# Expert weights read with consecutive rows in each partition, in a two-layer decoder trunk

**Profile.** How to read it: one execution, slowest core, us unless ns; L and a number is a source line. 1 busy time by engine, 2 the same in 40 slices (tenths; PEclk the granted TensorE clock), 3 DMA queues, 4 the chain that set the end, 5 groups by cost and what they waited for, 6 DMA issues and landing times.

```text
span 1083.1 us, 14189 instructions
## 1 busy us (share of the span) xinstructions
PE 1009.0 (93%) x5684; PEld 660.0 (61%) x5684; DVE 417.0 (39%) x779; ACT 257.4 (24%) x423; POOL 104.1 (10%) x78
## 2 busy tenths in 40 slices
PE   6999999999999999999989899999976999999984
PEld 5999885699857444443344799589734444444431
DVE  2866663655325222112113676464244122222114
ACT  3544346234301211111111433124201111111100
POOL 4400310120003000000000400040021000000000
PEclk9999999999999999999999999999997999999998
DMA  9946003443619999999999656237392999999991
GB/s 298 370 141 211 1 2 117 156 156 117 233 35 386 370 337 387 387 387 387 387 387 386 238 197 231 78 116 273 125 340 79 361 342 386 387 387 387 387 383 43
DMA packets 140505, 281.00 MB, mean 259 GB/s; under 512 B 4812, under 2 KB 7044, under 8 KB 140452
## 3 DMA queue, kind: packets, MB, share of 16 engines
q1 hardware_dynamic: 138112, 273.72, 69.8%
q10 hardware_dynamic: 2244, 6.38, 1.5%
q0 software_dynamic: 96, 0.14, 0.2%
HBM read 279.18 MB, written 1.05 MB: 259 GB/s over the span
## 4 chain that ended last, share of the span: by engine, by line
PE 77%; DMA 9%; DVE 8%; issue 3%; ACT 3%; POOL 0%; DVEq 0%; POOLq 0%; SPq 0%; ACTq 0%
PE ps L1615 36%; PE ps L1708 18%; PE ps L1716 8%; DMA ring<-in_moe_w_up 7%; PE ps L1728 5%; PE ps L1621 3%; PE ps L2018 2%; DVE ring_low L1486 2%; PE ps L2005 2%; PE ps L1626 2%; DMA ring<-in_ab_w_in 1%; ACT split L1055 1%; ACT arena L870 1%; DVE hn L1465 1%; DVE arena L1162 1%
## 5 line engine op out<-in xcount | busy, mean ns | idle before, releaser
L1615 PE MATMUL ps<-split 128*128 128x256 f32 x1312 | 240.4, 286 | 7.2 <-DVE split L1480 3.3
L1615 PEld LDWEIGHTS ps<-split 128*128 128x128 f32 x1312 | 205.8, 193 | 9.8 <-issue 4.9
L1708 PE MATMUL ps<-ring,hT 128*64 128x512 f32 x640 | 168.1, 593 | 0.3
L1615 PE MATMUL ps<-split,ring_low 128*128 128x256 f32 x496 | 141.2, 285 | 0.0
L1716 PE MATMUL ps<-ring,arena 128*64 128x512 f32 x512 | 114.3, 596 | 14.6 <-ACT arena L870 7.3
L1180 DVE TENSOR_TENSOR arena<-arena,ps 128x512 f32<-128x512 f32 x16 | 11.0, 688 | 301.8 <-PE ps L1708 301.8
L1486 DVE TENSOR_TENSOR ring_low<-ring,split 128x2048 fp32r<-128x2048 f32 (+1 forms) x41 | 96.8, 2366 | 59.1 <-ACT split L1055 59.1
L1708 PE MATMUL ps<-arena,hT 128*64 128x512 f32 x384 | 111.6, 592 | 0.5 <-DMA ring<-in_moe_w_up 0.5
L1708 PEld LDWEIGHTS ps<-ring,hT 128*64 128x64 f32 x640 | 54.6, 137 | 72.3 <-issue 70.0
L1615 PEld LDWEIGHTS ps<-split,ring_low 128*128 128x128 f32 x496 | 95.8, 193 | 0.0
L1055 ACT ACTIVATE split<-ring 128x2048 fp32r<-128x2048 f32 x41 | 77.9, 1908 | 67.6 <-PE ps L1615 55.0
(11 more groups left out here) (265 smaller groups left out, 1058.9 us busy)
## 6 DMA issues: line engine op xcount, KB each, us to landing
ring<-in_moe_w_down SPq DMA_DIRECT2D x64, 1024.0 KB, 14.0
ring<-in_moe_w_up SPq DMA_DIRECT2D x24, 2048.0 KB, 15.8
ring<-in_moe_w_gate SPq DMA_DIRECT2D x32, 1024.0 KB, 14.1
arena<-in_moe_w_gate SPq DMA_DIRECT2D x32, 1024.0 KB, 14.3
ring<-in_xa_w_kv SPq DMA_DIRECT2D x8, 2048.0 KB, 9.1
arena<-in_moe_w_up SPq DMA_DIRECT2D x8, 2048.0 KB, 17.5
ring<-in_ab_w_in SPq DMA_DIRECT2D x6, 2048.0 KB, 18.6
ring<-in_sc_w_in SPq DMA_DIRECT2D x6, 2048.0 KB, 19.5
```

The costliest lines, as they stand in the source:

```text
L1615: ins = M(dst, a, b, start=i == 0, stop=i == len(pairs) - 1)
L1708: ins = M(b[r, :], xgT[:, k, r], w[j][:, k, :], start=k == 0, stop=k == KD - 1)
```

**Old kernel.**

| | before |
|---|---|
| median of three runs | 1084.98 us (1083.8, 1084.98, 1087.44) |
| profiled execution, span | 1083.1 us |
| TensorE matmul busy | 1009.0 us, 93% |
| VectorE busy | 417.0 us, 39% |
| ScalarE busy | 257.4 us, 24% |
| GpSimd busy | 104.1 us, 10% |
| DMA, all queues | 281.00 MB in 140505 packets, mean 259 GB/s |
| of them under 512 B | 4812 |
| chain that ended last | TensorE 77%, DMA 9%, VectorE 8%, ScalarE 3% |

**Task.**

```python
h = layer_norm(DEEPNORM_ALPHA * h + y, ln_g[layer, 1], ln_b[layer, 1])
y = grouped_moe(h, router_w, router_b, moe_w_gate[layer], moe_w_up[layer], moe_w_down[layer])

# grouped_moe, after the routing (top 2 of 16 experts for each token):
for e in range(N_EXPERTS):
    hdn = jax.nn.silu(xt @ w_gate[e]) * (xt @ w_up[e])     # (256,1024) @ (1024,512), twice
    y = y + gates[:, e:e + 1] * (hdn @ w_down[e])          # (256,512) @ (512,1024)
```

**Change tried.** Partition p of a gate or up matrix now holds rows 8p to 8p + 7, which are one run of 16 KB in HBM (8 KB for half a gate matrix). Of a down matrix it holds rows 4p to 4p + 3, and the two loads of a down matrix take rows instead of columns, each partition 8 KB. Runs were 2 KB before.

To match, the layer norm ahead of the experts writes its result with the features permuted (feature 8p + k at column 128k + p), and GpSimd reads it back in the old order. The router's weights are read in the new order too (512 B runs where they were 64 B). Gain and bias of that layer norm, as values of a partition, come from four new small loads, `near`, of 32 B to each partition. The product of silu and up writes its 512 columns permuted. The down product now does rows 0 and 1 of both column halves, and then rows 2 and 3 of both.

```diff
+        near = sb("near", [P, DEPTH, 2, KD])
...
+        hid_in = hid.rearrange("p (k q) -> p q k", k=4)
...
+        def normed_in(s, t):
+            v = hn[:, t, :]
+            return v.rearrange("p (k q) -> p q k", k=KD) if s == 1 else v
...
             def expert_src(l, part, e):
                 w = (moe_w_gate, moe_w_up, moe_w_down)[part]
-                return w[l, e].rearrange("(k p) n -> p k n", p=P)
+                return w[l, e].rearrange("(p k) n -> p k n", p=P)
...
             def load_down(l, p):
-                for half in range(2):
-                    c = slice(half * BANK, (half + 1) * BANK)
+                for part in range(2):
+                    k = slice(2 * part, 2 * part + 2)
...
-                        sp.dma_start(expert_dst(l, 2, j)[:, :, c], expert_src(l, 2, 2 * p + j)[:, :, c]).then_inc(full, 16)
+                        sp.dma_start(expert_dst(l, 2, j)[:, k, :], expert_src(l, 2, 2 * p + j)[:, k, :]).then_inc(full, 16)
...
-                    pool.dma_start(wr[:], router_w.rearrange("(k p) e -> p k e", p=P)).then_inc(vec_in, 16)
+                    pool.dma_start(wr[:], router_w.rearrange("(p k) e -> p k e", p=P)).then_inc(vec_in, 16)
...
-                    link(nc.gpsimd.tensor_tensor(h[:, t, :], hn[:, t, :], gain[:, 0, :], ALU.mult))
+                    link(nc.gpsimd.tensor_tensor(h[:, t, :], normed_in(s, t), gain[:, 0, :], ALU.mult))
...
+            for l in range(DEPTH):
+                for i, w in enumerate((ln_g, ln_b)):
+                    act.dma_start(near[:, l, i, :], w[l, 1].rearrange("(p k) -> p k", k=KD)).then_inc(near_in, 16)
...
-                return par[:, 1, c:c + 1]
+                return near[:, l, 0, k:k + 1] if s == 1 else par[:, 1, c:c + 1]
...
-                    V.tensor_tensor(hid, silu, ps[:, BK["U"], :], ALU.mult).then_inc(ex_dve, 1)
+                    V.tensor_tensor(hid_in, silu, ps[:, BK["U"], :], ALU.mult).then_inc(ex_dve, 1)
...
-                        done(V.tensor_scalar(hn[:, t, :], h[:, t, :], lnm[:, t, 0:1], lnm[:, t, 2:3], ALU.subtract, ALU.mult))
+                        done(V.tensor_scalar(normed_in(s, t), h[:, t, :], lnm[:, t, 0:1], lnm[:, t, 2:3],
+                                             ALU.subtract, ALU.mult))
...
+                    weights(2, p)
                     for half in range(2):
-                        if half:
-                            for j in range(2):
-                                pe.wait_ge(right_full[j], 16 * (p + (l * PAIRS + 1)))
-                        else:
-                            weights(2, p)
                         if not first(p):
                             pe.wait_ge(ex_dve, n_dve(l, f"Y{2 + half}", p - 1))
-                        down_product(l, half).then_inc(ex_pe, 1)
+                        down_product(l, half, range(2))
+                    for j in range(2):
+                        pe.wait_ge(second_full[j], 16 * (p + (l * PAIRS + 1)))
+                    for half in range(2):
+                        down_product(l, half, range(2, 4)).then_inc(ex_pe, 1)
```

More of the change, by code:

```diff
@@ L478, in trunk_kernel @@
         odd_up_full = sem("odd_up_full")
-        right_full = [sem(f"right_full{j}") for j in range(2)]
+        second_full = [sem(f"second_full{j}") for j in range(2)]
         gate_halfway = sem("gate_halfway")
@@ L487, in trunk_kernel @@
         decay_in = sem("decay_in")
+        near_in = sem("near_in")
         stored = sem("stored")
@@ L617, in load_down @@
             def load_down(l, p):
-                for half in range(2):
-                    c = slice(half * BANK, (half + 1) * BANK)
+                for part in range(2):
+                    k = slice(2 * part, 2 * part + 2)
                     for j in range(2):
-                        if first(p) and half == 0:
+                        if first(p) and part == 0:
                             sp.wait_ge(*at(PE, stream[first_expert_slot[l] + 4 + j - RING][1]))
-                        full = right_full[j] if half else slot_full[ring_at(l, 2, j)]
-                        sp.dma_start(expert_dst(l, 2, j)[:, :, c], expert_src(l, 2, 2 * p + j)[:, :, c]).then_inc(full, 16)
+                        full = second_full[j] if part else slot_full[ring_at(l, 2, j)]
+                        sp.dma_start(expert_dst(l, 2, j)[:, k, :], expert_src(l, 2, 2 * p + j)[:, k, :]).then_inc(full, 16)
             def load_next_gate(l, p, odd):
@@ L892, in gain_col @@
                 c = (3 * l + s) * KD + k
-                return par[:, 1, c:c + 1]
+                return near[:, l, 0, k:k + 1] if s == 1 else par[:, 1, c:c + 1]
             def bias_col(l, s, k):
                 c = 48 + (3 * l + s) * KD + k
-                return par[:, 1, c:c + 1]
+                return near[:, l, 1, k:k + 1] if s == 1 else par[:, 1, c:c + 1]
             def psum(step):
@@ L917, in _ @@
                         act.wait_ge(*at(DVE, ("params",)))
+                        if (l, s) == (0, 1):
+                            act.wait_ge(near_in, 32 * DEPTH)
                         for k in range(4):
@@ L1232, in experts @@
                             dve.wait_ge(o["pe"], n_p + 3)
-                            V.tensor_tensor(hid, silu, ps[:, BK["U"], :], ALU.mult).then_inc(o["dve"], 1)
+                            V.tensor_tensor(hid_in, silu, ps[:, BK["U"], :], ALU.mult).then_inc(o["dve"], 1)
                             dve.wait_ge(o["pe"], n_p + 4)
@@ L1297, in _ @@
                         _, l, s, t, g = step
+                        if (l, s) == (0, 1):
+                            dve.wait_ge(near_in, 32 * DEPTH)
                         for k in range(4):
@@ L1709, in up_product, with down_product @@
                 return ins
-            def down_product(l, half):
+            def down_product(l, half, ks=range(4)):
                 b = ps[:, BK[f"O{half}"], :]
-                for k in range(4):
+                for k in ks:
                     for j in range(2):
```

**Forecast.** In the expert phases TensorE (29.23 us a pair) and DMA (32.5 us at 387 GB/s) were taken as close limits, with late weights after six pairs. 1085 - 8 of waiting + 1 of new costs = 1078 us, range 1073 to 1087.

**Effect.** The kernel now needs 0.88% less time.

The changed kernel takes 1075.32 us (median of 1073.15, 1073.45, 1077.18 and 1077.58) where the kernel before takes 1084.6 us in the same comparison: a ratio of 0.9912, 95% interval 0.9886 to 0.9938, so 0.6 to 1.1% faster. The profiled executions have spans of 1075.4 and 1083.1 us.

What follows compares the result with a forecast made beforehand.

Steps and rivals of the forecast that it cites:

- 8 us of waiting gone: Expert phases of both layers: waiting for late weights, about 4 us in a layer, some 8 us in both, goes.
- 1 us of new costs: Small costs outside the expert loads, mainly strided layer norm writes and four small loads: 1 us in the sum.
- late weights of the last two pairs: Expert phase: the load lead lasts six pairs, then weights come late; DMA costs about 4 us in a layer.
- 11 us of faster transfer: Expert loads: at 405 GB/s eight pairs win 11 us, more than the 4 us missing; only the wait can be won.
- the second half of gate: Point in pairs 6 and 7 (533.13 and 565.75): 32.62 us apart, 3.4 us over TensorE's pace.
- longer runs move faster: Expert loads: longer runs raise the rate from 387 to 405 GB/s, so a pair takes 31.1 us, not 32.5.
- a 4 KB load that landed in 4.9 us: The 1 MB load of mem in 4 KB runs: 2.6 us of transfer, or some 400 GB/s.
- costs of the permuted layer norm: Strided writes of the layer norm ahead of the router: perhaps 1 us in both layers.
- strided product of silu and up: Strided writes of the hidden product in the experts: claimed to hide behind scatter and gather.
- four small loads at the start: Four small loads at the kernel's start: cost put at under 1 us.
- strongest way to a slower kernel: Expert loads: 8 to 16 KB runs slow to 370 GB/s, 1.5 us more in each of 16 pairs, about 1109 us; slower 0.15.
- chance of 0.68 for faster: Whole kernel: faster by over 0.3% with 0.68, within 0.3% with 0.17, slower with 0.15.

**Why the prediction was right.**

The main cause of the measured outcome: in each layer's expert phase the weights had come 4.4 us late, since 387 GB/s could not keep up with TensorE, and the longer runs raised the rate to 423 to 428 GB/s. Each phase fell from 231.2 to 226.79 us, 8.73 us of the 9.3 us between the medians and more than the 7.7 us between the profiled spans. 226.79 us is TensorE's own time: leaving out 3.1 MB of weights a layer at the old rate gave the same 226.79 us.

- What was forecast was 1078 us: 8 us of waiting gone, and 1 us of new costs. Measured were 1075.32 us, inside the range of 1073 to 1087.
- That only the late weights of the last two pairs, some 4 us a layer, could be won, and no part of the 11 us of faster transfer beyond them, was right: 4.39 and 4.34 us. It was read from the distance of two product groups, 32.62 us for 29.23. The prediction calls them the second half of gate; they are the up products. It does not say which weights were late: ahead of the up products TensorE waited 0.2 us in layer 0, and 2.2 us for down weights. The total holds all the same.
- That longer runs move faster was right and was the uncertain step. The estimate was 405 GB/s, from a 4 KB load that landed in 4.9 us. Runs of 4 KB in all expert loads measured 409 to 421 GB/s, and the changed kernel 423 to 428. The size was 4 to 5% short, at no cost to the time.
- The costs of the permuted layer norm were put at 1 us in both layers together and came to about 2 us. In layer 1 its strided write, in the chain, took 1.07 us more. In layer 0 the write cost nothing, but GpSimd's read of the permuted result took longer, and a small VectorE subtraction of the routing lasted until GpSimd was done, 1.12 us for 0.19; the way from there to the experts grew by 0.92 us. This wait of VectorE for GpSimd was not foreseen. With long runs and shift taken out, all the rest of the change together cost 0.10 to 0.44%, or 1 to 5 us.
- The strided product of silu and up was to hide, and did: 1048 ns for 688, in no chain. The four small loads at the start were put at under 1 us, and no run isolates them.
- The strongest way to a slower kernel, runs of 8 to 16 KB slowing to 370 GB/s, did not come: the loads moved at 423 to 428 GB/s.
- What the forecast did not see is a second cause in the same diff. The kernel before places its weight buffers 128 B past a multiple of 256 B in the partition (the ring at byte 2176, the second gate buffers at 192384, the second up buffer at 176000). The new tile for gain and bias is 128 B and lies ahead of the arena, so the arena's weight buffers now start at multiples of 256 B. With an unused tile of 128 B there and nothing else, 2 KB loads into the arena moved at 408 GB/s and the phases took 227.7 and 227.5 us. With 256 B they stayed at 387 GB/s and 231.2 us.
- Either cause is enough for most of the gain, so they do not add up. Long runs alone gave 226.8 us, the complete change without the shift gave 226.79 us, the shift alone 227.5 to 227.7 us, and with neither it was 231.1 to 231.3 us. In the changed kernel the runs do the work and the shift adds nothing to the phases.
- The new order of the down loads and of the down product is not what removed the wait: with that order kept and both causes out, the phases took 231.1 and 231.3 us.

The chance of 0.68 for faster rested on one short load of 4 KB runs; the sum rested on the count of late microseconds in the last pairs, and this count is what held the time so closely. Part of the closeness is luck: the new costs were twice those forecast, and the medians differ by 9.3 us where the profiled spans differ by 7.7.

**What to carry to other kernels.**

Where loads run at a flat rate that is just short of TensorE's pace, first sum how late they come at the end of the phase: this, and not the gain in rate, is what faster loads can return. Then look at both costs of a packet, its length and where it starts: here 4 KB runs gave as much time as 16 KB runs, and a start of all weight buffers at a multiple of 256 B gave as much as either, for one unused tile of 128 B. When a diff adds or removes a tile, compare the addresses of all tiles behind it before its effect is put down to its logic, and keep a control run in which the tile alone is added. When an instruction gets slower off the chain, look at what the engines beside it do next: here slower work on GpSimd cost 0.9 us through VectorE.

**What the runs showed of the hardware.**

- The rate of a 2 KB load depended on the start of its destination in the partition: 387 GB/s at 128 B past a multiple of 256 B, 408 to 409 GB/s at a multiple, both flat when all buffers start alike: 387 over 185 us in the kernel before, 408 over 150 us with ring and arena moved. The sources were the same. The Trainium skill, page "DMA: Bandwidth & Descriptors", section "How a descriptor splits into AXI transactions", says of a read that its transactions must start at a multiple of 256 B and that the bytes fetched ahead of a descriptor's start still cost. Here it is the side written to that starts off a multiple, and the direction is the same, at 5%.
- Longer runs to buffers 128 B past a multiple of 256 B: 387 GB/s at 2 KB, 409 to 410 in stretches of 4 KB runs, 422 over 20 us of gate and up loads in 8 and 16 KB runs (434 in the fastest stretch shown). The Trainium skill, same page, section "Why small descriptors are slow (HBM only)", names a fixed overhead for each packet, of about three cycles. By the figures of both sections, with 32 B a cycle and the rule for reads taken to hold for the written side too, an estimate for 2 KB is 64 + 3 cycles at a multiple of 256 B and 68 + 3 at 128 B past it, a ratio of 0.944; measured was 387 / 408 = 0.949. No run here shows that this is the mechanism.
- VectorE can wait inside an instruction for GpSimd. In the changed kernel a VectorE subtraction of two operands in SBUF, 32 elements in each partition, started at 340.30 while a GpSimd operation on two SBUF operands ran. It took 1.12 us and ended at 341.42, when GpSimd's had ended at 341.37; with GpSimd done it took 0.19 us. A copy and a reduction of one operand each, from PSUM and from SBUF, ran during the same GpSimd operation in their usual 0.41 and 0.19 us.
- TensorE's granted clock differed from one execution to the next with the same work. In the profiled execution of the changed kernel it was at its lower level of 1.2 GHz from about 11 to 18 us and for most of 24 to 32 us, after TensorE had had little to do from 8 to 13 us; before it was at 2.4 GHz there, after a like pause:

```profile
14.00:18.00 4.00, 3.68 (x9) 2.99 (x10) 0.00 (x0) 0.79 (x1) 0.00 (x0) 1.00 1.07 376
...
24.00:32.00 8.00, 8.00 (x70) 8.00 (x70) 5.42 (x12) 3.94 (x6) 3.42 (x1) 1.00 1.05 387
```

```profile
14.00:18.00 4.00, 4.00 (x11) 3.16 (x10) 0.13 (x2) 1.91 (x1) 0.02 (x1) 0.50 1.06 382
...
24.00:32.00 8.00, 8.00 (x44) 8.00 (x44) 4.78 (x12) 3.94 (x7) 2.80 (x1) 0.57 1.05 387
```

  The first fence is the kernel before, the second the changed kernel; the last three columns are granted clock, DMA share and GB/s. The 112 products from the first weights on took 22.02 us at this clock and 18.23 us at full clock, and the changed kernel's first of them came 1.26 us earlier (13.06 for 14.32), so the stage ended alike. The four executions of the changed kernel fell into pairs, 1073.15 and 1073.45 us with a mean clock of 0.984, 1077.18 and 1077.58 us with 0.977 and 0.976. Such a spread hides a difference of 2 us in the medians; the lengths of the expert phases, at full clock throughout, repeat to 0.01 us where TensorE sets the pace and to 0.2 us where all weights come at 387 GB/s.
